# Encoder layer: four sums of x rebuilt on chip instead of reloaded, and a new order around block 2

**Profiler page.** The page is one execution under the profiler, slowest core; times in us unless marked ns, Lnnn a source line. Parts: engine busy times, 40 slices in busy tenths (PEclk is TensorE's granted clock), DMA queues, the critical chain, the costliest instruction groups (busy, mean ns, idle before and its releaser), DMA issues.

```text
span 1034.9 us, 12973 instructions
## 1 busy us (share of the span) xinstructions
PE 1010.9 (98%) x4642; PEld 837.1 (81%) x4642; DVE 674.8 (65%) x777; ACT 473.3 (46%) x694; POOL 616.4 (60%) x374
## 2 busy tenths in 40 slices
PE   8999999999999999999979999999999999999996
PEld 6888888888888888877867788787887878888885
DVE  5745665104655654757887787878778488839755
ACT  4155445212555456475738476574846741102022
POOL 4653434457344433544488999999999734385223
PEclk9999999999999999999999999999999999999999
DMA  8143334565524211435452534435243788937012
GB/s 328 61 144 115 126 104 147 181 225 172 171 80 143 82 49 44 146 119 214 146 162 89 153 92 143 124 121 157 88 138 88 240 294 324 337 103 285 1 61 102
DMA packets 64629, 152.59 MB, mean 147 GB/s; under 512 B 6848, under 2 KB 7232, under 8 KB 64448
## 3 DMA queue, kind: packets, MB, share of 16 engines
q1 hardware_dynamic: 55936, 129.78, 37.9%
q10 hardware_dynamic: 8640, 22.11, 5.5%
HBM read 110.98 MB, written 40.89 MB: 147 GB/s over the span
## 4 chain that ended last, share of the span: by engine, by line
PE 82%; DVE 6%; POOL 6%; issue 3%; ACT 2%; DMA 1%; SPq 0%; DVEq 0%; ACTq 0%; POOLq 0%
PE proj L828 13%; PE proj L830 13%; PE proj L829 13%; PE proj L1015 6%; PE proj L1021 5%; PE proj L1019 5%; POOL w_lo L727 4%; PE aux L828 3%; PE aux L830 3%; PE aux L829 3%; PE aux L892 3%; PE aux L874 2%; PE proj L1130 1%; PE proj L1129 1%; PE aux L1130 1%
## 5 line engine op out<-in xcount | busy, mean ns | idle before, releaser
L692 POOL TENSOR_SCALAR w_hi<-raw 128x1024 fp32r<-128x1024 f32 (+1 forms) x46 | 60.8, 1323 | 256.2 <-PE proj L828 202.1
L828 PE MATMUL proj<-xt_hi,w_hi 128*128 128x512 f32 x480 | 193.8, 404 | 1.6 <-DVE xt_lo L1542 1.5
L830 PE MATMUL proj<-xt_hi,w_lo 128*128 128x512 f32 x480 | 187.9, 392 | 0.0
L829 PE MATMUL proj<-xt_lo,w_hi 128*128 128x512 f32 x480 | 187.8, 391 | 0.0
L727 POOL TENSOR_TENSOR w_lo<-raw,w_hi 128x512 fp32r<-128x512 f32 x66 | 126.4, 1919 | 4.4
L695 POOL TENSOR_TENSOR w_lo<-raw,w_hi 128x1024 fp32r<-128x1024 f32 (+1 forms) x46 | 124.4, 2705 | 3.8
L830 PEld LDWEIGHTS proj<-xt_hi,w_lo 128*128 128x128 f32 x480 | 90.1, 188 | 19.8
L828 PEld LDWEIGHTS proj<-xt_hi,w_hi 128*128 128x128 f32 x480 | 90.3, 188 | 17.8 <-DVE xt_lo L1542 2.4
L829 PEld LDWEIGHTS proj<-xt_lo,w_hi 128*128 128x128 f32 x480 | 90.4, 188 | 14.1
L1015 PE MATMUL proj<-xt_hi,w_hi 128*128 128x512 f32 x224 | 87.9, 392 | 1.5 <-POOL w_lo L727 1.5
L1021 PE MATMUL proj<-xt_hi,w_lo 128*128 128x512 f32 x224 | 87.3, 390 | 0.0
(11 more groups left out here) (193 smaller groups left out, 2462.6 us busy)
## 6 DMA issues: line engine op xcount, KB each, us to landing
raw<-stream SPq DMA_DIRECT2D x52, 512.0 KB, 4.2
presum_a<-stream SPq DMA_DIRECT2D x42, 256.0 KB, 2.9
sums<-presum_a SPq DMA_DIRECT2D x42, 256.0 KB, 2.0
raw<-sums SPq DMA_DIRECT2D x38, 256.0 KB, 2.7
spill<-part ACTq DMA_DIRECT2D x16, 512.0 KB, 2.8
merges<-stage_out ACTq DMA_DIRECT2D x32, 256.0 KB, 3.4
raw<-stream SPq DMA_DIRECT2D x31, 256.0 KB, 2.7
raw_half<-stream SPq DMA_DIRECT2D x21, 256.0 KB, 2.8
```

The lines of the kernel that those rows point to most:

```text
L692: nc.gpsimd.tensor_scalar(hi, raw[:, raw_slot, cols], 1.0, 0.0, ALU.mult, ALU.add)\
L828: begun = nc.tensor.matmul(bank, wh, mov_hi, start=first, stop=False)
L829: nc.tensor.matmul(bank, wh, mov_lo, start=False, stop=False)
L830: return begun, nc.tensor.matmul(bank, wl, mov_hi, start=False, stop=last)
```

**Old kernel.**

- time, median of 3 (lowest to highest): 1034.33 us (1033.54 to 1036.68)
- profiled execution: time, span: 1036.68 us, 1034.9 us
- busy share of the span: TensorE, VectorE, GpSimd, ScalarE: 98%, 65%, 60%, 46%
- TensorE's waits from 470 to 640 us: for GpSimd's w_lo 4.1 us (4 times, longest 2.1), for ScalarE's state 3.0 (2, 2.3), for VectorE's stage_out 1.1 (1)
- granted TensorE clock, share of full: 520 to 540, 540 to 560: 1.00, 0.91

**Task.**

```python
proj = jnp.einsum('bsd,de->bse', x, w_in[l]) + b_in[l]
q, k, v, g_attn, x_rnn, g_rnn, m_attn, m_rnn = jnp.split(proj, split_at, axis=-1)
...
attn = _window_attention(q, k, v, attn_sink[l]) * jax.nn.silu(g_attn)
xc = _centred_depthwise_conv(x_rnn, conv_w[l], conv_b[l])
rnn = _bidirectional_rglru(xc, lru_wa[l], lru_ba[l], lru_wx[l], lru_bx[l],
                           lru_lambda[l]) * jax.nn.silu(g_rnn)
merged = (jax.nn.sigmoid(m_attn) * jnp.einsum('bse,ed->bsd', attn, w_branch_attn[l])
          + jax.nn.sigmoid(m_rnn) * jnp.einsum('bse,ed->bsd', rnn, w_branch_rnn[l]))
out = jnp.einsum('bsd,de->bse', merged, w_out[l]) + b_out[l]
x = _layernorm(ALPHA * x + out, ln_gain[l], ln_bias[l])
```

**Change tried.** t3 is no longer made from a fresh copy of x by DMA. VectorE forms it from the high and low parts on the chip: hi(1) - hi(0), lo(1) - lo(0), and their sum, for each of two chunks; six operations on 128x1024 in place of two. The four DMAs of 512 KB and their semaphores go. On VectorE, the second merge sum of block 2 (twin_sum(m, 1)) moves ahead of the scans. On ScalarE, block 2's merge_gate(m, 1) moves behind the store of block 2's state, and early_copy(m, 3) to the start of block 3, as in later blocks.

```diff
--- before.py
+++ after.py
@@ -424,7 +424,6 @@
         t_summed = sem("t_summed")
         t_hi_done = sem("t_hi_done")
         t_split = sem("t_split")
-        t3_landed = [sem(f"t3_landed{i}") for i in range(2)]
         t3_step = sem("t3_step")
         t3_hi_done = sem("t3_hi_done")
         t3_split = sem("t3_split")
@@ -594,21 +593,12 @@
                 sp.dma_start(raw_half[:, 2, :], stream[:, COLS["gates", b][0]:COLS["gates", b][0] + HALF])\
                     .then_inc(gates_landed, 16)
 
-            def load_t3(c):
-                ks = slice(2 * c, 2 * c + 2)
-                if c == 0:
-                    sp.wait_ge(filled[0], FILLS["x", PLAIN + 1] + 1)
-                for dst, k in ((t3[3], 2 * c), (t3[2], 2 * c + KT // 2)):
-                    sp.dma_start(dst[:, ks, :], x_t[:, k:k + 2, second_half]).then_inc(t3_landed[c], 16)
-
             for i in range(3):
                 sp.wait_ge(presum_stored[i], (16, 32, 16)[i] * len(TWINS))
             for q in range(len(TWINS)):
                 for i in range(7):
                     load_half(7 * q + i)
                     if i == 3 and q == 0:
-                        load_t3(0)
-                        load_t3(1)
                         load_gates(PLAIN)
                     if i == 2 and q not in MERGES:
                         load_gates(TWINS[q][1][1] + 1)
@@ -1347,7 +1337,7 @@
                     copy(dst[:, k, :], src).then_inc(t_hi_done, 1)
 
             def t3_high(c):
-                act.wait_ge(t3_step, c + 1)
+                act.wait_ge(t3_step, 3 * c + 3)
                 ks = slice(2 * c, 2 * c + 2)
                 copy(t3[0][:, ks, :], t3[3][:, ks, :]).then_inc(t3_hi_done, 1)
 
@@ -1423,7 +1413,7 @@
             for b in range(RNN_BLOCKS):
                 last_one = b == RNN_BLOCKS - 1
                 q, m = twin_of(b), merge_of(b)
-                if b > PLAIN:
+                if b >= PLAIN:
                     early_copy(m - (2 if q is not None else 1), 3)
                 if b < PLAIN:
                     pad_x(b + 1, FILLS["x", b + 1])
@@ -1510,12 +1500,8 @@
                         t3_high(1)
                     early_copy(m, 2)
                     merge_gate(m, 0)
-                    if b == 2:
-                        merge_gate(m, 1)
-                        early_copy(m, 3)
                     store_state(b)
-                    if b >= PLAIN:
-                        merge_gate(m, 1)
+                    merge_gate(m, 1)
 
             for d in range(KT):
                 act.wait_ge(merged_done, d + 1)
@@ -1793,8 +1779,13 @@
             def t3_sums(c):
 
                 ks = slice(2 * c, 2 * c + 2)
-                dve.wait_ge(t3_landed[c], 32)
-                tt(t3[3][:, ks, :], t3[2][:, ks, :], t3[3][:, ks, :], ALU.subtract).then_inc(t3_step, 1)
+                if c == 0:
+                    dve.wait_ge(filled[0], FILLS["x", PLAIN + 1] + 1)
+                for part in range(2):
+                    tt(t3[part + 2][:, ks, :], b22[part][:, ks, :].bitcast(f32), t3[part][:, ks, :].bitcast(f32),
+                       ALU.subtract).then_inc(t3_step, 1)
+                dve.wait_ge(t3_step, 3 * c + 2)
+                tt(t3[3][:, ks, :], t3[2][:, ks, :], t3[3][:, ks, :], ALU.add).then_inc(t3_step, 1)
 
             def t3_low(c):
                 ks = slice(2 * c, 2 * c + 2)
@@ -1896,9 +1887,8 @@
                     h_low(5)
                 if b == 2:
                     twin_sum(m, 0)
+                    twin_sum(m, 1)
                 scans(b)
-                if b == 2:
-                    twin_sum(m, 1)
                 if b == 1:
                     t_sums(0)
                     silu_gate(b)
```

**Estimate beforehand.** TensorE, busy for 98% of the span, was taken to pace the kernel; gated sum 1.0, ScalarE's order 1.8 and clock 0.4 summed to 3.2 us later, 1037.5 us, range 1034.3 to 1040.5.

**Effect.** Slower: a run takes 0.77% more time than it did.

| | kernel before | kernel after |
|---|---|---|
| time, median (lowest to highest) | 1033.95 us (1033.54 to 1036.68) | 1042.93 us (1042.21 to 1043.52) |
| ratio, 95% interval | | 1.0077 (1.0064 to 1.0088) |
| span of the profiled execution | 1034.9 us | 1040.6 us |

The kernel became slower by 0.77% by the ratio, which is 8 us, and by 9.0 us between the two medians of the table. An increase of 3.2 us was forecast (to 1037.5 us, range 1034.3 to 1040.5).

A forecast was written before the change was run, and what follows sets the result against it.

The forecast's parts named there:

- Which wait sets the time: TensorE's 2.32 us wait for ScalarE's first sigmoid of block 3, before it resumes at 542.33, was claimed to decide.
- two earlier waits: TensorE's waits of 2.1 us for weights and 1.1 us for the merge sum would go, only lengthening the sigmoid wait.
- The cost of the four added operations: Four more VectorE operations on 128x1024, at some 1.6 us each, would cost 6.4 us before block 2's gated sum.
- The idle time that would be won: Removing the reload of x would remove VectorE's idle times of 0.99, 1.09 and 3.33 us, 5.4 in all.
- the delay of the gated sum: Block 2's gated sum on VectorE would end about 1 us later, from added operations against removed idle time.
- ScalarE's order: A merge sigmoid, its store and an early copy between state store and block 3's first sigmoid would add 1.8 us.
- VectorE's order: Moving block 2's merge sum ahead of the scans would leave VectorE's total alone.
- The clock: After a longer idle, TensorE would resume at the lower clock for somewhat longer, 0.4 us by guess.

**Why the kernel got slower, and why the prediction was too small.**

**The main cause, stated outright.** The change puts more work on the chain that TensorE waits for. In block 2, TensorE pauses until VectorE has finished the gated sum and ScalarE the first sigmoid of block 3. The six operations that now form t3 on VectorE take 12.97 us, against 3.23 us for the two they replace, while the idle time that the reload had caused was only 3.63 us in an execution of usual length. The gated sum ends 6.2 us later. ScalarE's new order adds 1.5 us. Behind the longer pause, eight of the twelve matmuls of block 3's second gates run at half clock, which adds 1.6 us. That makes 9.3 us at that place and 8.5 us of span. With four of the six operations left out, and all else of the change kept, the kernel took 1037.14 us in place of 1042.93, and the gated sum ended 6.0 us sooner. With the sums on chip and the old orders, it took 1040.05 us, 5.9 us over the kernel before.

**Which wait sets the time: right in the main.** The prediction said that TensorE's wait for the first sigmoid of block 3 decides, and that two earlier waits, for weights and for the merge sum, would go but only lengthen this one. The wait for the sigmoid grew to 6.63 us, from 2.32 us in the first profile of the kernel before and 1.15 in a second one. What it said of the earlier waits was only half right. The wait for weights was 2.10 us in that first profile, 0.40 in the second and 0.23 after the change, and the product behind it (number 4 of the first twin) began at 521.91 to 521.95 us in all three. The wait for the merge sum was 1.14 us in the first profile and absent in the second; after the change it was 1.40 us, ahead of another product. And the product that reads t3 began 0.1 us behind VectorE's last operation on t3, at 531.33 us, after a stop of 0.93 us that the kernel before did not have (the profile names no releaser for it). The long pause behind these stops took them in, so they cost nothing of their own.

**The cost of the four added operations: wrong, and the largest error.** They were put at 6.4 us, at "some 1.6 us" each, between 1.2 us alone and 2.3 us beside a busy GpSimd. The six ran at 1.62 to 2.32 us, 2.16 on average, and the t3 sums grew by 9.7 us, 3.3 more than forecast. The second of the two old sums ran in 1.22 us in a quiet moment: GpSimd was waiting for the gate weights whose load stood behind the reload. In the first profile of the kernel before it stood idle during all of that sum, in the second from 515.7 to 518.2 us, and the sum ran from 517.56 to 518.78. Without the reload the weights were issued at the same time (513.20 us, against 513.02 in the second profile) but landed sooner, and GpSimd's work filled that very gap. Timeline of GpSimd in the second profile of the kernel before, then in the kernel after:

```profile
518.23 1.03 POOL L761 TENSOR_SCALAR gates_hi<-raw_half 128x512 fp32r<-128x512 f32 x1 [2.53 <-DMA raw_half<-stream]
519.35 1.30 POOL L764 TENSOR_TENSOR gates_lo<-raw_half,gates_hi 128x512 fp32r<-128x512 f32 x1
520.60 3.53 POOL L727 TENSOR_TENSOR w_lo<-raw_half,w_hi 128x512 fp32r<-128x512 f32 x2
```

```profile
513.74 2.15 POOL L717 TENSOR_TENSOR w_lo<-raw,w_hi 128x512 fp32r<-128x512 f32 x1
515.89 1.55 POOL L751 TENSOR_SCALAR gates_hi<-raw_half 128x512 fp32r<-128x512 f32 x1
517.53 2.14 POOL L754 TENSOR_TENSOR gates_lo<-raw_half,gates_hi 128x512 fp32r<-128x512 f32 x1
519.63 4.51 POOL L717 TENSOR_TENSOR w_lo<-raw_half,w_hi 128x512 fp32r<-128x512 f32 x2
```

From 514.65 to 527.40 us GpSimd was busy for 12.66 of 12.75 us. The price to take was the upper one: 4 x 2.3 us, and 1 us for the old sum that lost its quiet place, 10.2 us together, where 9.7 were measured. GpSimd won nothing by its earlier start either: it began 2.3 us sooner (515.89 against 518.23), but its splits ran slower beside VectorE, and the last of these rows ends at 524.14 us against 524.13. The Trainium skill's page "SBUF — State Buffer", section "Who interferes with whom", states that a VectorE instruction with two inputs in SBUF contends with a GpSimd instruction that reads SBUF. The traces agree: 1.23 us with GpSimd idle throughout (the second old sum in the first profile), 2.2 to 2.3 us with it busy for five of the six new operations, and 1.62 us for the sixth. No run took GpSimd's work away, so this reason for the slower operations rests on comparing traces; that the added operations make the loss is shown by the kernel with four of them left out, which was 5.8 us faster.

**The idle time that would be won: wrong by 1.8 us.** The prediction took 5.4 us from a profile whose execution lasted 1036.68 us, while its fellows took 1033.5 to 1034.3. A second profile of the same kernel, of an execution of 1033.92 us, shows 3.63 us. Both errors, 3.3 and 1.8 us, lie in one term, the delay of the gated sum, which was put at 1.0 us and measured 6.2.

**ScalarE's order: right in size.** It was put at 1.8 us and measured 1.5 (0.45 us from gated sum to sigmoid before, 1.98 after). With that order put back alone the pause shrank by 1.52 us, the next product began 1.1 us sooner, and the kernel took 1041.28 us; the intervals of the two kernels overlap, so it is the trace that carries this share, not the time.

**VectorE's order: right.** The prediction said that moving the merge sum ahead of the scans leaves VectorE's total alone. With that move alone put back the kernel took 1042.39 us in place of 1042.93, and the intervals overlap.

**The clock: too small.** It was put at 0.4 us, on the thought that TensorE already resumed at the lower clock before. In an execution of usual length it did not: after a pause of 1.15 us the gates took 2.87 us. After the change they took 4.44 us, 1.6 more, with a granted clock of 0.50 from 546 to 550 us. In the first profile of the kernel before they had taken 4.29 us behind a pause of 2.32, so by that profile alone nearly no such cost was to be seen.

**The shares don't add up to a sum of kernels.** The sums alone cost 5.9 us and the orders alone 4.6, together 10.5, against 8 to 9 for the whole. The sums alone let TensorE take part of its wait and its slow matmuls while VectorE was still working. Of the orders' 4.6 us, 1.5 are ScalarE's sequence and 2.4 the slow gates. The gated sum also ended 1.8 us later there. Of that, 0.6 us were there before the first operation that was moved, so they are not the order's; whether the rest belongs to the order is left open. A part of these losses was won back behind the gates.

**What to carry to other kernels.**

Before a reload is replaced by arithmetic, find the engine that the pacing engine waits for, and price the new operations as they run beside the neighbours they will have afterwards: an earlier load also wakes another engine earlier. When the profiled execution is 3 us off its fellows, the waits in it may not be the usual ones, and a second profile is worth more than finer sums from the first. An operation placed between the end of a chain and the instruction that frees the pacing engine delays that engine by its whole length, here 1.5 us for a sigmoid of 0.63 us with its store and a copy.

**What the runs showed of the hardware.**

- The clock that TensorE is granted after a pause does not follow from the pause's length in any simple way in these traces. After 1.15 us there were no slow matmuls, and the 12 gate matmuls took 2.87 us. After 2.32 us they took 4.29 us; after 3.97 us, 5.16; after 4.42 us, 5.28; after 5.11 us, 4.97; and after 6.63 us, only 4.44. In the longest pause the granted clock had fallen before the pause ended (0.84 from 542 to 546 us, with TensorE idle; the gates began at 548.12 us). After nearly the same wait, 3.05 us in one kernel and 3.02 in another, the next product ran at the lower clock in the one and at the full clock in the other.
- A VectorE subtraction of 128x1024 float32 took 1.23 us beside an idle GpSimd and 2.31 us beside a busy one. GpSimd pays too: its split of gates_lo (128x512) took 1.28 us where VectorE stood idle and 2.14 us where it was busy.
